# Filters of both layers in one pass, weights ahead of the tokens, and layer 1's first weight units inside layer 0's result stage

## What was changed

- The filters of both layers are made once, at the start: their hidden layers side by side on 128 partitions, the decays on ScalarE from a per-partition scale, the squares and the final scaling and sums on GpSimd, and the spectra on TensorE inside layer 0's first projection. Layer 1 has no filter work left.
- At the start the synchronising engine's queue first loads small tables, then the first three modulation units, and then the tokens (`xT`), which were loaded from GpSimd's queue. The units' splits follow the filter's first steps without steps of its normalisation between them, and the fourth unit's ScalarE split comes after the norm's reciprocal root.
- In layer 0's result stage, a quarter of a layer 1 modulation unit is split per step on ScalarE (from step 2) and VectorE (from step 6), and TensorE forms two of the four modulation products, after steps 11 and 14. Layer 1's squares and sums begin chunk by chunk as the additions end.
- In both layers the second projection unit is split after the tokens are normed, not before.
- In attention the probabilities themselves are scaled on VectorE (128 x 512 or 128 x 256) in place of the diagonal matrix (128 x 128), and are turned by a plain transpose.
- `ws` and `bs` live in the arena and are loaded after the query sums.

```diff
--- before.py
+++ after.py
-        kfilt = sb("kfilt", [P, 2, 2, HY])
+        kfilt = sb("kfilt", [P, DEPTH, 2, 2, HY])
...
                 if l > 0:
                     sp.wait_ge(*after("results_ready", l - 1))
-                    for p in range(RING):
-                        mod_load(p)
-                    sp.wait_ge(*after("moe_added", l - 1))
-                for k, (dst, src) in enumerate((
-                        (zT[0:EMB, :], ins["zT"]), (fw, ins["fw"][l]), (tneg[0:1, :], ins["tneg"]),
-                        (dec[0:1, :], ins["decay"][l:l + 1]), (cosk, ins["cosk"]), (sink, ins["sink"]))):
-                    sp.dma_start(dst, src).then_inc(*now("filter_loaded", l, k, by=16))
-                    if l == 0 and k == 1:
-                        for q, (d, small_src) in enumerate(((cols[:], ins["cols"]), (cT[:], ins["cT"]), (ident[:], ins["ident"]),
-                                                            (ones[:], ins["ones"]))):
-                            sp.dma_start(d, small_src).then_inc(*now("small_loaded", q, by=16))
+                else:
+                    for k, (dst, src) in enumerate(((cT[:], ins["cT"]), (cols[:], ins["cols"]), (zT[0:EMB, :], ins["zT"]), (fw, ins["fw"]),
+                                                    (dec, ins["decay"]), (tneg, ins["tneg"]), (b3, ins["b3"]))):
+                        sp.dma_start(dst, src).then_inc(*now("start_loaded", k, by=16))
+                for p in range(RING):
+                    mod_load(p)
+                if l == 0:
+                    sp.dma_start(ones[:], ins["ones"]).then_inc(*now("tables_loaded", 0, by=16))
+                    sp.dma_start(xT[:, :, 0:LX], ins["xT"]).then_inc(*now("x_loaded", 0, by=16))
+                    sp.dma_start(xT[:, :, LX:T], ins["ctxT"]).then_inc(*now("x_loaded", 1, by=16))
+                    sp.dma_start(cosk, ins["cosk"]).then_inc(*now("tables_loaded", 1, by=16))
+                    sp.dma_start(sink, ins["sink"]).then_inc(*now("tables_loaded", 2, by=16))
...
+            for lf in range(DEPTH):
+                for c in range(2):
+                    pool.wait_ge(*after("filter_dve", "k", lf, c))
+                    tt(ksq[:, lf, c], kf[:, lf, c], kf[:, lf, c], ALU.mult).then_inc(*now("filter_squared", lf, c))
+            pool.wait_ge(*after("x_loaded", 1))
             for k, (dst, src) in enumerate((
-                    (cos_s[:], ins["cos_s"]), (sin_s[:], ins["sin_s"]), (rope[:], ins["rope"]),
+                    (ident[:], ins["ident"]), (cos_s[:], ins["cos_s"]), (sin_s[:], ins["sin_s"]), (rope[:], ins["rope"]),
                     (rgain[:], ins["rgain"]), (rw[:], ins["rw"]), (rb[:], ins["rb"]), (tables[:], ins["tables"]),
-                    (halves[:], ins["halves"]), (ws[:], ins["ws"][0]), (bs[:], ins["bs"][:, 0]))):
+                    (halves[:], ins["halves"]))):
                 pool.dma_start(dst, src).then_inc(*now("const_loaded", k, by=16))
+            pool.wait_ge(*after("filter_act", "rsqrt"))
+            for lf in range(DEPTH):
+                quarters = kf[:, lf].rearrange("p c (d t) -> p (c d) t", d=2)
+                link(tt(quarters, quarters, krs[:, lf * HY:lf * HY + HY].unsqueeze(1).to_broadcast([P, 4, HY]), ALU.mult))
+                link(nc.gpsimd.memset(kf[0:1, lf, 0, HY:2 * HY], 0.0))
+                link(tt(kab[:, lf, 0], kf[:, lf, :, 0:HY], kf[:, lf, :, HY:2 * HY], ALU.add))
+                tt(kab[:, lf, 1], kf[:, lf, :, HY:2 * HY], kf[:, lf, :, 0:HY], ALU.subtract).then_inc(*now("filter_ab", lf))
             for l in range(DEPTH):
-                if l > 0:
-                    pool.wait_ge(*after("gm_biased", l - 1, 1))
-                    pool.dma_start(ws[:], ins["ws"][l]).then_inc(*now("spatial_loaded", l, 0, by=16))
-                    pool.dma_start(bs[:], ins["bs"][:, l]).then_inc(*now("spatial_loaded", l, 1, by=16))
+                pool.wait_ge(*after("query_sums", l))
+                pool.dma_start(ws, ins["ws"][l]).then_inc(*now("spatial_loaded", l, 0, by=16))
+                pool.dma_start(bs, ins["bs"][:, l]).then_inc(*now("spatial_loaded", l, 1, by=16))
...
+                def spectrum(lf, f):
+                    bank = ((5, 6), (7, 0))[lf][f]
+                    if f == 0:
+                        pe.wait_ge(*after("filter_ab", lf))
                     for part, table in ((0, cosk), (1, sink)):
                         for c in range(2):
-                            last = mm(ps[6 + f][:, part * 256:part * 256 + 256], table[:, c, f * P:f * P + P],
-                                      kab[:, part, c, :], c == 0, c == 1)
-                    last.then_inc(*now("filter_pe", l, "spec", f))
+                            last = mm(ps[bank][:, part * 256:part * 256 + 256], table[:, c, f * P:f * P + P],
+                                      kab[:, lf, part, c, :], c == 0, c == 1)
+                    last.then_inc(*now("filter_pe", "spec", lf, f))
+                if l == 0:
+                    pe.wait_ge(*after("start_loaded", 6))
+                    mm(ps[0][:, 0:256], fw[0:EMB, 0:2 * HID], zT[0:EMB, 0:256], True, True).then_inc(*now("filter_pe", "mm", 0))
+                    pe.wait_ge(*after("filter_act", "sin", 0))
+                    mm(ps[0][:, 256:512], fw[:, 2 * HID:4 * HID], fh[:, 0, :], True, True).then_inc(*now("filter_pe", "mm", 1))
+                    pe.wait_ge(*after("filter_act", "sin", 1))
+                    for lf in range(DEPTH):
+                        rows = slice(lf * HID, lf * HID + HID)
+                        for c in range(2):
+                            mm(ps[(2, 4, 5, 6)[2 * lf + c]][:, :], fh[rows, 1, c * P:c * P + P], fw[rows, 4 * HID:FW],
+                               True, True).then_inc(*now("filter_pe", "k", lf, c))
+                        modulate(lf)
+                    pe.wait_ge(*after("tables_loaded", 2))
+                    for lf in range(DEPTH):
+                        for c in range(2):
+                            pe.wait_ge(*after("filter_squared", lf, c))
+                            for d in range(2):
+                                last = mm(ps[0][:, lf * HY:lf * HY + HY], ones[:], ksq[:, lf, c, d * HY:d * HY + HY],
+                                          c == 0 and d == 0, c == 1 and d == 1)
+                    last.then_inc(*now("filter_pe", "ssq"))
+                    modulate(2)
+                else:
+                    pe.wait_ge(*after("y_added", l - 1, 3))
...
+                        if which == 0 and l == 1 and k == 3:
+                            modulate(2)
...
                 s = unit(0)
                 for k in range(KD):
+                    if l == 0 and k in (4, 6):
+                        spectrum(0, k // 2 - 2)
                     pe.wait_ge(*after("h_ready", l, 0, k))
                     last = mm3(ps[2][:, 0:n], weights(s, k, QR, 0, P), (h[:, k, 0, 0:n], h[:, k, 1, 0:n]), k == 0, k == KD - 1)
                 last.then_inc(*now("q_low", l, 0))
+                if l == 0:
+                    spectrum(1, 0)
+                    spectrum(1, 1)
...
-                    pe.wait_ge(*after("diag_ready", l, t))
+                    pe.wait_ge(*after("prob_ready", l, t))
                     if t >= 3:
                         pe.wait_ge(*after("prob_turned", l, t - 3))
                     for c in range((kz - ka) // P):
-                        last = mm(ps[3 + t % 3][:, c * P:c * P + P], prob[:, t % 3, c * P:c * P + P], diag[:, t % 3, :], True, True)
+                        last = nc.tensor.transpose(ps[3 + t % 3][:, c * P:c * P + P], prob[:, t % 3, c * P:c * P + P], ident[:])
...
                         result_turn(i + 2)
+                    if l == 0 and i in (11, 14):
+                        if i == 11:
+                            pe.wait_ge(*after("y_added", l, 2))
+                        for m in range(4):
+                            modulation(l + 1, i // 14, m)
...
+            def split_quarter(l, p, q):
+                if q == 0:
+                    act.wait_ge(*landed(l, p))
+                    if p >= RING:
+                        act.wait_ge(s_used, seq_unit(l, p - RING) + 1)
+                c = slice(q * UNIT // 4, q * UNIT // 4 + UNIT // 4)
+                last = f(whi[:, p % RING, c], stage[:, p % RING, c], ACT.Copy)
+                if q == 3:
+                    last.then_inc(s_hi, 1)
...
-                if l > 0:
-                    act.wait_ge(*after("moe_added", l - 1))
-                for i in range(2):
-                    act.wait_ge(*after("filter_dve", l, "arg", i))
-                    f(fh[0:HID, i, :], fr_[0:HID, :], ACT.Sin).then_inc(*now("filter_act", l, "sin", i))
-                    split_at(l, i)
-                for c in range(2):
-                    act.wait_ge(*after("filter_pe", l, "mm", 2 + c))
-                    f(decay[:, c, :], ps[4 + c][:, :], ACT.Exp).then_inc(*now("filter_act", l, "decay", c))
...
```

(141 more changed lines are left out.)

67 lines of the change are left out of this document (14 added, 53 removed).

## What the kernel has to compute

```python
def hyena_filters(L, w1, b1, w2, b2, w3, b3, freq, decay):
    ...
    hdn = jnp.sin(f32(freq) * (z @ f32(w1) + f32(b1)))
    hdn = jnp.sin(f32(freq) * (hdn @ f32(w2) + f32(b2)))
    k = (hdn @ f32(w3) + f32(b3)).reshape(L, HY_DIRS, HY_WIDTH)
    k = k * jnp.exp(-t_unit[:, None, None] * jnp.abs(f32(decay))[None])
    return k * lax.rsqrt(jnp.sum(k * k, axis=(0, 1), keepdims=True) + EPS)
...
    for l in range(DEPTH):
        mod = jnp.split((silu_c @ w_mod[l] + b_mod[l])[:, None, :], N_MOD, axis=-1)
        ...
        h = modulate(x, norm1_g[l], mod[0], mod[1])
        y, _, _ = token_mixer(h, lp, rope, (k_c, v_c))
        x = x + mod[2] * y
        x = x + mod[5] * moe_ffn(modulate(x, norm2_g[l], mod[3], mod[4]),
                                 router_w, router_b, moe_w_gate[l], moe_w_up[l], moe_w_down[l])
```

## Baseline

| | |
|---|---|
| measured time | 1789.85 us (1789.52 to 1790.64) |
| profiled execution | 1788.29 us, span 1786.5 us |
| busy | PE 79%, DVE 62%, ACT 55%, POOL 1% |
| mean granted clock of TensorE | 0.889 of full |
| layer 0: first normed chunk of tokens on DVE | 80.8 us after the start |
| end of layer 0's last addition to `xT` | 1025.1 us |
| layer 1: first normed chunk of tokens on DVE | 1094.0 us |
| one step of the result stage, repeating | 2.16 us: PE 1.73 us in its eight placing products; ACT idle 1.48 us and DVE idle 1.41 us |

### Profiler output for the unedited kernel

How to read it: one execution, slowest core, us unless ns; L and a number is a source line. 1 busy time by engine, 2 the same in 40 slices (tenths; PEclk the granted TensorE clock), 3 DMA queues, 4 the chain that set the end, 5 groups by cost and what they waited for, 6 DMA issues and landing times.

```text
span 1786.5 us, 37739 instructions
## 1 busy us (share of the span) xinstructions
PE 1405.3 (79%) x16121; PEld 1043.8 (58%) x16122; DVE 1108.7 (62%) x1340; ACT 983.0 (55%) x1059; POOL 10.0 (1%) x20
## 2 busy tenths in 40 slices
PE   3598899799988679999994845968789856676664
PEld 1345555444443379999994423546678636666663
DVE  3534545346481766888882455455657667899972
ACT  3746543245441647878781256544456356888871
POOL 1000000000000000000000000000000000000000
PEclk9798999999989789999997956979899867988886
DMA  8311204055551107999981433222637514999980
GB/s 303 126 48 41 100 1 142 1 188 190 188 184 54 55 3 288 347 357 345 344 293 48 144 127 116 76 95 81 226 131 278 205 33 156 393 394 395 395 304 25
DMA packets 148590, 322.43 MB, mean 180 GB/s; under 512 B 4730, under 2 KB 16478, under 8 KB 148496
## 3 DMA queue, kind: packets, MB, share of 16 engines
q1 hardware_dynamic: 147296, 317.20, 49.3%
q0 software_dynamic: 1200, 3.87, 0.6%
HBM read 320.00 MB, written 1.05 MB: 180 GB/s over the span
## 4 chain that ended last, share of the span: by engine, by line
PE 56%; DVE 16%; ACT 12%; DMA 10%; issue 4%; DVEq 1%; SPq 0%; ACTq 0%
PE banks L478 55%; DVE wlo L1454 9%; DMA stage<-in_moe_w_up 9%; ACT whi L1055 6%; ACT arena L1055 5%; DVE arena L1454 3%; DMA stage<-in_w_mod 1%; DVE arena L1462 1%; ACT L1055 1%; ACT h L1055 1%; PE banks L1026 1%; DVE xT L1462 0%; DVEq L2018 0%; DVE arena L1458 0%; DVEq L2017 0%
## 5 line engine op out<-in xcount | busy, mean ns | idle before, releaser
L1454 DVE TENSOR_TENSOR wlo<-stage,whi 128x2048 bf16<-128x2048 f32 (+3 forms) x252 | 670.3, 2690 | 220.3 <-ACT whi L1055 220.1
L478 PE MATMUL banks<-arena,whi 128*128 128x144 bf16 (+3 forms) x6656 | 593.5, 227 | 128.6 <-DVE wlo L1454 100.6
L1055 ACT ACTIVATE whi<-stage 128x2048 bf16<-128x2048 f32 (+3 forms) x252 | 553.1, 2224 | 40.2 <-DMA stage<-in_moe_w_gate 18.0
L478 PEld LDWEIGHTS banks<-arena,whi 128*128 128x128 bf16 x6656 | 468.6, 103 | 171.5 <-issue 96.9
L478 PE MATMUL banks<-arena,wlo 128*128 128x144 bf16 (+3 forms) x3328 | 550.5, 227 | 1.5 <-issue 1.5
L1055 ACT ACTIVATE arena<-banks 128x512 f32<-128x512 f32 (+4 forms) x355 | 180.3, 533 | 445.0 <-PE banks L478 391.3
L478 PE MATMUL banks<-arena 128*128 128x128 bf16 (+8 forms) x1544 | 260.0, 330 | 108.4 <-DVE arena L1458 33.1
L478 PEld LDWEIGHTS banks<-arena,wlo 128*128 128x128 bf16 x3328 | 332.3, 103 | 21.0 <-issue 4.5
L478 PE MATMUL banks<-h,whi 128*128 128x512 bf16 (+1 forms) x1248 | 299.9, 334 | 37.7 <-DVE h L1454 35.5
L478 PEld LDWEIGHTS banks<-arena 128*128 128x128 bf16 (+4 forms) x1544 | 167.1, 150 | 185.1 <-issue 69.2
L478 PE MATMUL banks<-h,wlo 128*128 128x512 bf16 (+1 forms) x624 | 208.2, 334 | 0.0
(11 more groups left out here) (146 smaller groups left out, 822.7 us busy)
## 6 DMA issues: line engine op xcount, KB each, us to landing
stage<-in_moe_w_gate SPq DMA_DIRECT2D x64, 1024.0 KB, 9.6
stage<-in_moe_w_up SPq DMA_DIRECT2D x64, 1024.0 KB, 7.9
stage<-in_moe_w_down SPq DMA_DIRECT2D x64, 1024.0 KB, 8.5
stage<-in_w_mod SPq DMA_DIRECT2D x24, 2048.0 KB, 9.0
stage<-in_w_in SPq DMA_DIRECT2D x14, 2048.0 KB, 7.9
stage<-in_w_out SPq DMA_DIRECT2D x4, 2048.0 KB, 8.8
stage<-in_w_in SPq DMA_DIRECT2D x6, 1024.0 KB, 5.5
stage<-in_w_pa SPq DMA_DIRECT2D x4, 1024.0 KB, 5.1
```

The lines of the kernel that those rows point to most:

```text
L478: return nc.tensor.matmul(o, a, b, start=start, stop=stop)
L1055: return nc.scalar.activation(o, i, func, **kw)
L1454: return nc.vector.tensor_tensor(o, a, b, op)
```

## Expected

No engine was taken as full where the change acts most: layer 1's start was a serial chain through filter, splits and norm. 46 + 5 - 2 = 49 us saved gave 1741 us, between 1728 and 1755.

## Measured

Run time went down by 2.9%.

The changed kernel took 1738.02 us (median of four, 1736.18 to 1741.0) against 1789.68 us for the kernel before on the same chip: a ratio of 0.9708, with a 95% interval from 0.9694 to 0.9722, so 52 us less (50 to 55). The profiled executions differ by a little less, 1786.5 to 1738.8 us of span; the traced execution of the changed kernel is the slowest of its four.

What follows compares the result with a forecast made beforehand.

Steps and rivals of the forecast that it cites:

- two of its terms: Layer 0's start, expected to save 5 us, and attention, expected to lose 2 us.
- Layer 1's start: From layer 0's last addition to layer 1's first normed chunk: near 19 us in place of 69, less 3.5 us, 46 us saved.
- The 19 us: Left behind layer 0's additions: about 8 us unit rest, sums and modulation products, 4 us reciprocal root, 5.7 us projection split.
- the quarters fit into the idle time of the other steps: Layer 0's result stage: quarter splits, 0.9 us ScalarE and 1.1 us VectorE, should fit idle times of 1.48 and 1.41 us.
- Layer 0's start: Kernel start: first normed chunk near 72 us instead of 80.93, spectra give back about 4 us, net 5 us saved.
- the four unit splits would bind on VectorE: Layer 0's start: four splits of 4.4 us each behind longer filter steps bind; first normed chunk near 72 us.
- Loading the units ahead of the tokens: Layer 0's start: the first modulation unit, loaded ahead of x, lands near 14 us instead of 22.8 us.
- The cost of the spectra behind the norm: Layer 0's start: the spectra of both layers, moved behind the norm, give back about 4 us.
- Attention: Both layers' attention: longer scaling on VectorE, at most 10 us over 48 tiles, perhaps 2 us reaching TensorE and lost.
- plain transposes of the same size win little: Attention on TensorE: turning by plain transpose instead of a diagonal-matrix product gains little; no size given.
- The scaling: Attention on VectorE: 546 ns for 128 x 512 against 286 ns for 128 x 128, at most 10 us over 48 tiles.
- The large term: Layer 1's start: with the filter and most unit splits gone from its serial chain, 46 us saved.

## Afterwards

### Why the prediction of 1741 us was right in its sum and wrong in two of its terms

The main cause of the gain is that layer 1's hyena filter no longer stands between layer 0's last addition and layer 1's norm. With the filters of both layers made at the start and none of layer 1's weight units split early, the rest of the change in place, the kernel took 1750.65 us against 1790.3 us, so 39.7 of the roughly 52 us. These 39.7 us also hold what the turns in attention bring. Cleaner is the span between the result stage and layer 1's attention, where 36.6 of 47.1 us went. Some 2.5 us of the 36.6 belong to a further part of the change: one projection unit's rest (3.36 us) stands ahead of layer 1's first normed chunk where two (5.83 us) stood. No run parts the two. The early units alone, each layer's filter kept, brought 0.12% with an interval that touches no change, and still left 61.8 us of waits behind the last addition; on top of the filter's removal they brought the remaining 12 us. Filter and splits ran side by side, and the filter's chain was the longer one, so the splits could be seen only once it was gone.

- Layer 1's start, forecast as 46 us saved: right. The stretch from the last addition to the first normed chunk fell from 69.0 to 18.3 us (19 forecast), and the result stage grew by 4.3 us (3.5 forecast), 46.4 us saved. The 19 us were forecast as 8 us for sums and modulation products, 4 us for the reciprocal root and 5.7 us for a projection unit's split, which add up to 17.7 us; they took 7.6, 4.6 and 6.1 us. Of the 4.3 us, 1.1 us are a quarter of a unit that stands ahead of the first additions in VectorE's queue, which the forecast had left out; the two modulation products took the rest. That the quarters fit into the idle time of the other steps was right: one took VectorE 1.22 us (1.1 forecast) and left 0.28 us of 1.41 us, and the step kept its 2.16 us.
- Layer 0's start, forecast as 5 us saved: wrong, nothing clear was saved. Attention began 1.05 us later in one traced execution of the changed kernel and 0.04 us later in another, and executions with the old start differ among themselves by 1.9 us. The step that failed is that the four unit splits would bind on VectorE and bring the first normed chunk to 72 us. It came at 77.46 us. VectorE stood idle for 18.46 us ahead of the fourth unit's rest, because ScalarE splits that unit only after the norm's reciprocal root. Moving that one split ahead of the tokens' squares brought the chunk to 67.3 us (76.35 us in the changed kernel's second trace) and the kernel to 1732.49 us, 6.4 us less than the changed kernel. Loading the units ahead of the tokens gave little either: the first unit's rest started at 26.39 us, before the change at 26.50 us, since ScalarE took the unit at 21.09 us, behind both sines (22.86 us before), and VectorE only behind the filter's first products. The cost of the spectra behind the norm, forecast as 4 us, was about right: 3.4 us, all of it layer 1's, as TensorE formed layer 0's while it waited for normed chunks.
- GpSimd's work beside VectorE was not in the sum. While GpSimd did the filter's last sums, VectorE's first two normed chunks took 3.42 us instead of 1.29 us and the fourth unit's rest 4.87 instead of 4.42 us. The small step that makes the gains took 1.05 us instead of 0.17 us. Together the step and the rest held the first chunk up by 1.3 us, of the 5.5 us by which it missed the forecast 72 us, and the first chunk's own 1.68 us instead of 0.61 us cost 1.1 us more. With those sums on VectorE the slow-down was gone and the time was the same (ratio 0.9719 against 0.9718), so in this kernel it does not matter for the total where the sums stand. Once the fourth unit is split sooner it may: the sums then slow VectorE's low halves as well, one to 2.60 us from 0.69 us. No run joins the two edits.
- Attention, forecast as 2 us lost: wrong in sign. The plain turns with the scaled probabilities, put alone into the kernel before, saved 5.5 us (4 to 7). The step that failed is "plain transposes of the same size win little": a float32 product was two matmul instructions per turn and a transpose is one, and 92 turns of layer 0's attention kept TensorE busy 18.1 us instead of 29.7 us. The scaling was judged rightly, 486 ns for 128 x 512 against the 546 ns assumed, some 7.5 us more on VectorE over the 48 tiles where at most 10 us were forecast, and it does cost: TensorE waited 15.5 us for it in that stretch, 8.2 us before.
- The large term, 46 us at layer 1's start, was right in its mechanism. The two wrong terms, some 5 us too high and 6 to 9 us too low, nearly cancelled, and that is luck: it is why 1741 us stood 3 us from the measured 1738 us.

What stays open is the size of the attention's gain: the timed runs show 5.5 us of it, the traces less. In the traces with plain turns layer 1's attention is 3.2 to 3.7 us shorter, and about 3 us are gone again before its experts begin. That is no accident of one execution. From the end of layer 1's attention to the clearing of the pads, the same work on TensorE took 207.1 and 207.2 us in the two traces with turns by a product, with TensorE busy for 168.6 and 168.7 us. It took 210.0 to 210.3 us in all six with plain turns, with TensorE busy for 172.3 us. TensorE's granted clock, a mean of its levels of 1.2 and 2.4 GHz, is lower there. The rows show that whole stretch and 30 us around the gMLP's first activations (window: length; busy us and count on PE, PEld, DVE, ACT and POOL; granted clock, DMA share, GB/s), first of the kernel before:

```profile
1250.40:1457.56 207.16, 168.66 (x1560) 137.67 (x1561) 128.34 (x176) 108.09 (x127) 0.00 (x0) 0.90 0.51 181
1283.50:1313.50 30.00, 22.82 (x176) 18.59 (x175) 11.41 (x24) 13.69 (x28) 0.00 (x0) 0.89 0.00 1
```

then of the changed kernel:

```profile
1200.12:1410.38 210.26, 172.29 (x1560) 139.77 (x1561) 128.28 (x176) 108.30 (x127) 0.00 (x0) 0.89 0.50 179
1233.00:1263.00 30.00, 22.83 (x155) 18.18 (x153) 11.41 (x24) 11.92 (x25) 0.00 (x0) 0.83 0.00 1
```

The same 1560 products kept TensorE busy 3.6 us longer, and 30 us with the same busy time held 155 of them instead of 176. So the 3 us go with a lower granted clock, and the lower clock goes with the plain turns. Why the clock differs behind them was not tested by a run, nor why the timed runs gain more than the traces.

### What to carry to other kernels

Work that depends on weights alone belongs ahead of the data, if the start can take it in: with both filters in it the start here stayed as long as it was, within the 2 us by which executions differ, and some 34 to 37 us went where the layers met. When two chains run side by side, judge a change to one by what is left once the other is gone; the early units were worth 2 us beside the filter and 12 us without it. After moving work, look for the engine that idles longest on the new chain and ask which instruction in the other engine's queue stands ahead of the one it waits for: one line moved there gave 6 us more.

### What the runs showed of the hardware that was not expected

In these rows GpSimd and VectorE nearly exclude each other on operations with two inputs from memory. GpSimd's square of 128 x 512 took 1.03 us beside short VectorE steps and 5.15 us when a unit's rest of 4.42 us began just before it on VectorE:

```profile
24.85 1.03 POOL L470 TENSOR_TENSOR arena<-arena 128x512 f32<-128x512 f32 x1 [24.42 <-DVE arena L1512]
26.55 5.15 POOL L470 TENSOR_TENSOR arena<-arena 128x512 f32<-128x512 f32 x1 [0.66 <-DVE arena L1512]
```

```profile
26.39 4.42 DVE L1512 TENSOR_TENSOR wlo<-stage,whi 128x4096 bf16<-128x4096 f32 x1
```

The first two rows are GpSimd's timeline after the change, the third VectorE's. The second square ended at 31.70 us, 0.9 us after VectorE's split did. The Trainium skill, "Trainium Architecture — The Big Picture", section "What this means for kernel authors", says that the port pair shared by the two engines is "an exclusive lock (not a bandwidth split)"; the trace agrees for this pair.

A float32 turn of 128 x 128 by transpose kept TensorE busy for 0.197 us (18.1 / 92) and by a product with a diagonal matrix for 0.323 us (29.7 / 92), 1.6 times as long. The Trainium skill, "TensorE: Matmul & The Clock Gate", section "Terms", calls the transpose mode four times faster for FP32; the measurement here is 1.6 times, and it decides.
